# Where a weight chunk's low part is written: beside the raw chunk, or over it

### What does this kernel compute?

```python
def first_block(...):                       # two layers
    for l in range(DEPTH):
        h = rmsnorm(x, norm_pre[l])
        ... = split_cols(h @ w_in[l])
        ...                                 # five branches: recurrence, convolutions, attention
        for n, yb in enumerate((y_hg, y_cf, y_sc, y_at, y_mem)):
            term = jax.nn.sigmoid(h @ w_gate[l, n]) * (yb @ w_branch[l, n])
            merged = term if merged is None else merged + term
        x = x + rmsnorm(merged @ w_out[l], norm_post[l])

def second_block(...):                      # two layers
    for layer in range(DEPTH):
        mix = ...                           # sparse attentions, or stick-breaking attention
        x = layer_norm(DEEPNORM_ALPHA * x + mix, ...)
        ffn = hierarchical_moe(x, ...)      # below
        x = layer_norm(DEEPNORM_ALPHA * x + ffn, ...)

    # hierarchical_moe: combine[s, e] is zero except for two experts of a token
    h = jax.nn.silu(jnp.einsum('sd,edf->sef', xs, w_gate)) * jnp.einsum('sd,edf->sef', xs, w_up)
    return jnp.einsum('sef,efd->sd', h * cs[..., None], w_down)
```

### Which lines change?

The low part of a chunk is written over the raw chunk, in its landing buffer (`ring` and `wL` now share their memory). The two low buffers are thereby given up; there are four landing buffers and three high buffers. In the expert stages, once the gathered tokens are made, the two halves of `XHL` serve as a fifth landing buffer and a fourth high buffer; the fifth landing buffer (it lies in `work` and `XHL`) is not used by the last two experts, the fourth high one is. A landing buffer is now held until the last matmul of its chunk and is loaded anew only then; before, it was loaded anew after the split. Buffers are picked oldest first. The order in which each engine does its work is not changed.

```diff
-RING = 3
+RING = 4
+HIGHS = 3
...
-        ring = sb("ring", [P, RING, KT * CW])
...
-        wH, wL = (sb(name, [P, 2, KT * CW], F32R) for name in ("wH", "wL"))
...
+        ring, = beneath(("ring", [P, RING, KT * CW]))
+        wL = sb("wL", [P, RING, KT * CW], F32R)
+        wH = sb("wH", [P, HIGHS, KT * CW], F32R)
...
-        split_slot, split_prev, cast_by_scalar = [], [], []
-        slot_user, slot_order = [None] * 4, [0, 1, 2, 3]
+        raw_slot, raw_prev, high_slot, high_prev, cast_by_scalar = [], [], [], [], []
+        SPARE, GATE_HIGH = RING, HIGHS + 1
+        raw_user, raw_order = [None] * (RING + 1), list(range(RING + 1))
+        high_user, high_order = [None] * (HIGHS + 2), list(range(HIGHS + 2))
...
-            return landed[i % RING], 16 * sum(len(c[0]) for c in chunks[i % RING:i + 1:RING])
+            mine = [c for c, slot in zip(chunks[:i + 1], raw_slot) if slot == raw_slot[i]]
+            return landed[raw_slot[i]], 16 * sum(len(c[0]) for c in mine)
...
+        def oldest(order, slots):
+
+            slot = min(slots, key=order.index)
+            order.remove(slot)
+            order.append(slot)
+            return slot
+
+        def new_chunk(parts, last_item, n, width, spare):
+
+            slot = oldest(raw_order, range(RING + 1 if spare else RING))
+            chunks.append((parts, last_item, n, width))
+            raw_slot.append(slot)
+            raw_prev.append(raw_user[slot])
+            raw_user[slot] = last_item
+            return slot
+
+        def raw_tile(i):
+            return ring[:, raw_slot[i], :] if raw_slot[i] < RING else work[:, 0:KT * CW]
+
+        def low_tile(i):
+            return wL[:, raw_slot[i], :] if raw_slot[i] < RING else XHL[:, 0, :]
+
+        def high_tile(n):
+
+            if high_slot[n] == GATE_HIGH:
+                return hsR[:, 0, 0, 0:3 * NSA_H * KT]
+            return wH[:, high_slot[n], :] if high_slot[n] < HIGHS else XHL[:, 1, :]
+
         def next_chunk(pe, parts, last_item):
 
             i = len(chunks)
-            chunks.append((parts, last_item, None, CW))
+            slot = new_chunk(parts, last_item, None, CW, False)
             pe.wait_ge(*landed_at(i))
-            return ring[:, i % RING, :]
-
-        def split_tiles(slot):
-
-            if slot == 3:
-                return tuple(hsR[:, 0, a, 0:3 * NSA_H * KT] for a in range(2))
-            return (wH[:, slot, :], wL[:, slot, :]) if slot < 2 else (XHL[:, 0, :], XHL[:, 1, :])
-
-        def next_split(pe, parts, last_item, width=CW, slots=(0, 1), scalar=False):
+            return ring[:, slot, :]
+
+        def next_split(pe, parts, last_item, width=CW, spare=(False, False), scalar=False, alone=False):
 
             n = len(splits)
             splits.append(len(chunks))
-            chunks.append((parts, last_item, n, width))
-            slot = min(slots, key=slot_order.index)
-            slot_order.remove(slot)
-            slot_order.append(slot)
-            split_slot.append(slot)
-            split_prev.append(slot_user[slot])
+            new_chunk(parts, last_item, n, width, spare[0])
+            slot = GATE_HIGH if alone else oldest(high_order, range(HIGHS + 1 if spare[1] else HIGHS))
+            high_slot.append(slot)
+            high_prev.append(high_user[slot])
             cast_by_scalar.append(scalar)
-            slot_user[slot] = last_item
+            high_user[slot] = last_item
             pe.wait_ge(split_ready, n + 1)
-            return split_tiles(slot)
+            return high_tile(n), low_tile(splits[n])
...
-                        slot_user[2] = ("gx", l, hi - 1)
+                        raw_user[SPARE] = high_user[HIGHS] = ("gx", l, hi - 1)
...
-                three = lambda i, part: (0, 1, 2) if i > 2 or (i, part) == (2, 1) else (0, 1)
+                def spare(i, part):
+
+                    turned_in = i > 2 or (i, part) == (2, 1)
+                    return turned_in and i < N_EXP - 2, turned_in
...
-                                        (0, 1, 2) if i else (0, 1), by_scalar("dn", i))
+                                        (0 < i < N_EXP - 2, i > 0), by_scalar("dn", i))
                     noted("dn", i)
-                    assert i < N_EXP - 2 or split_slot[-1] < 2
...
             for i, (parts, _, _, _) in enumerate(chunks):
-                if i >= RING:
-                    _, last_item, n, _ = chunks[i - RING]
-                    if n is None:
-                        sp.wait_ge(*filled_at(last_item))
-                    else:
-                        sp.wait_ge(split_ready, n + 1)
+                if raw_prev[i] is not None:
+                    sp.wait_ge(*done_at(raw_prev[i]))
                 for at, n, src in parts:
                     if isinstance(src, tuple):
                         src = expert_rows(*src)
-                    dst = ring[:, i % RING, :].rearrange("p (k n) -> p k n", k=src.shape[1])
+                    dst = raw_tile(i).rearrange("p (k n) -> p k n", k=src.shape[1])
                     if n is not None:
                         dst = dst[:, :, at:at + n]
-                    sp.dma_start(dst, src).then_inc(landed[i % RING], 16)
+                    sp.dma_start(dst, src).then_inc(landed[raw_slot[i]], 16)
...
-                    eng.wait_ge(*done_at(split_prev[n]))
-                    act(split_tiles(split_slot[n])[0], ring[:, splits[n] % RING, :], ACT.Copy).then_inc(act_high, 1)
+                    eng.wait_ge(*done_at(high_prev[n]))
+                    act(high_tile(n), raw_tile(splits[n]), ACT.Copy).then_inc(act_high, 1)
...
-                    raw_w = cut(ring[:, splits[n] % RING, :])
-                    high, low = map(cut, split_tiles(split_slot[n]))
+                    raw_w, high, low = map(cut, (raw_tile(splits[n]), high_tile(n), low_tile(splits[n])))
                     eng.wait_ge(*landed_at(splits[n]))
                     if cast_by_scalar[n]:
                         eng.wait_ge(act_high, nth(ve, act_high))
                     else:
-                        if split_prev[n] is not None:
-                            eng.wait_ge(*done_at(split_prev[n]))
+                        if high_prev[n] is not None:
+                            eng.wait_ge(*done_at(high_prev[n]))
```

More of the change, by code:

```diff
@@ L219, in build @@
         emptied = [sem(f"bank{i}_emptied") for i in range(8)]
-        landed = [sem(f"chunk{i}_landed") for i in range(RING)]
+        landed = [sem(f"chunk{i}_landed") for i in range(RING + 1)]
         x_loaded = [sem(f"x{t}_loaded") for t in range(T)]
@@ L440, in highs_first, with columns @@
                 return last
-            def columns(key, parts, token_major=False, width=CW, arrivals=None, slots=(0, 1), scalar=False, mid=None):
-                w_h, w_l = (a.rearrange("p (k n) -> p k n", k=KT) for a in next_split(eng, parts, key, width, slots, scalar))
+            def columns(key, parts, token_major=False, width=CW, arrivals=None, spare=(False, False), scalar=False, mid=None):
+                w_h, w_l = (a.rearrange("p (k n) -> p k n", k=KT) for a in next_split(eng, parts, key, width, spare, scalar))
                 ps = open_bank(eng, key)
@@ L724, in _ @@
             columns(("rope", 0), [rows8(w_ab, o_kc, CW)], arrivals=transposed(("xT", 0)))
-            gw_h, gw_l = (a.rearrange("p (k n) -> p k n", k=KT) for a in next_split(eng, [rows8(w_ab, o_ga, 3 * NSA_H)], "gaT", 3 * NSA_H, (3,)))
+            gate_tiles = next_split(eng, [rows8(w_ab, o_ga, 3 * NSA_H)], "gaT", 3 * NSA_H, alone=True)
+            gw_h, gw_l = (a.rearrange("p (k n) -> p k n", k=KT) for a in gate_tiles)
             ps = open_bank(eng, "gaT")
@@ L984, in front @@
                     if dense(i):
-                        columns(("g", l, i), [(0, HID, ("moe_w_gate_2", l, who, 0, KT))], slots=three(i, 0),
+                        columns(("g", l, i), [(0, HID, ("moe_w_gate_2", l, who, 0, KT))], spare=spare(i, 0),
                                 scalar=by_scalar("f1", i), mid=first)
@@ L989, in front @@
                             job()
-                        columns(("u", l, i), [(0, HID, ("moe_w_up_2", l, who, 0, KT))], slots=three(i, 1),
+                        columns(("u", l, i), [(0, HID, ("moe_w_up_2", l, who, 0, KT))], spare=spare(i, 1),
                                 scalar=by_scalar("f2", i), mid=second)
@@ L1002, in front @@
                         w_h, w_l = (a.rearrange("p (k n) -> p k n", k=half) for a in next_split(
-                            eng, parts, (("gu1", l, i), ("gu", l, i))[c], CW, three(i, c), by_scalar(("f1", "f2")[c], i)))
+                            eng, parts, (("gu1", l, i), ("gu", l, i))[c], CW, spare(i, c), by_scalar(("f1", "f2")[c], i)))
                         noted(("f1", "f2")[c], i)
```

### What does the profiler show before the change?

How to read it: one execution, slowest core, us unless ns; L and a number is a source line. 1 busy time by engine, 2 the same in 40 slices (tenths; PEclk the granted TensorE clock), 3 DMA queues, 4 the chain that set the end, 5 groups by cost and what they waited for, 6 DMA issues and landing times.

```text
span 1420.1 us, 22646 instructions
## 1 busy us (share of the span) xinstructions
PE 1345.6 (95%) x9134; PEld 1206.0 (85%) x9134; DVE 1088.1 (77%) x1410; ACT 605.8 (43%) x877; POOL 61.0 (4%) x90
## 2 busy tenths in 40 slices
PE   7999999998999999999999989999989989999997
PEld 6999889996998988997897779888779767888876
DVE  6888797667887898657877795778776688667786
ACT  3534432235243332343215545556631373455664
POOL 1110100003000000000201200000000000000000
PEclk9999999999999999999999999999999999999999
DMA  8535744544554633643652144888846405468882
GB/s 261 179 115 168 259 130 157 167 147 134 162 166 149 206 121 120 197 165 111 206 179 90 49 132 147 270 273 283 292 158 203 151 2 177 138 218 277 286 281 105
DMA packets 194999, 249.65 MB, mean 176 GB/s; under 512 B 5786, under 2 KB 168858, under 8 KB 194896
## 3 DMA queue, kind: packets, MB, share of 16 engines
q1 hardware_dynamic: 189136, 227.66, 49.2%
q0 software_dynamic: 5072, 18.73, 3.8%
q10 hardware_dynamic: 688, 1.82, 0.3%
HBM read 246.09 MB, written 2.10 MB: 175 GB/s over the span
## 4 chain that ended last, share of the span: by engine, by line
PE 64%; DVE 20%; ACT 6%; DMA 5%; issue 3%; POOL 1%; SPq 0%; DVEq 0%; ACTq 0%; POOLq 0%
PE bank L458 34%; PE bank L482 8%; DVE wL L1876 7%; PE bank L1067 4%; PE bank L676 4%; PE bank L1010 4%; DMA ring<-in_moe_w_down 3%; ACT wH L1729 2%; DVE wH L1874 2%; PE bank L1048 2%; DMA ring<-in_w_in 1%; DVE proj L2046 1%; PE bank L508 1%; PE bank L556 1%; DMA ring<-in_moe_w_up 1%
## 5 line engine op out<-in xcount | busy, mean ns | idle before, releaser
L458 PE MATMUL bank<-hH,wH 128*128 128x256 f32 x1648 | 477.5, 290 | 13.4 <-DVE wL L1876 13.4
L1876 DVE TENSOR_TENSOR wL<-ring,wH 128x2048 fp32r<-128x2048 f32 x181 | 415.1, 2293 | 90.1 <-ACT wH L1729 71.2
L458 PE MATMUL bank<-hL,wH 128*128 128x256 f32 x1648 | 466.2, 283 | 0.0
L458 PE MATMUL bank<-hH,wL 128*128 128x256 f32 x1648 | 466.1, 283 | 0.0
L458 PEld LDWEIGHTS bank<-hH,wH 128*128 128x128 f32 x1648 | 315.8, 192 | 24.5 <-DVE wL L1876 19.3
L458 PEld LDWEIGHTS bank<-hL,wH 128*128 128x128 f32 x1648 | 316.0, 192 | 1.1 <-issue 0.2
L458 PEld LDWEIGHTS bank<-hH,wL 128*128 128x128 f32 x1648 | 315.8, 192 | 0.0
L1729 ACT ACTIVATE wH<-ring 128x2048 fp32r<-128x2048 f32 x65 | 124.7, 1918 | 69.6 <-PE bank L1067 18.9
L1874 DVE CAST wH<-ring 128x2048 fp32r<-128x2048 f32 x68 | 83.5, 1228 | 34.2 <-PE bank L458 16.0
L1454 ACT ACTIVATE big<-bank 128x512 f32<-128x512 f32 x40 | 23.9, 598 | 148.3 <-PE bank L458 148.2
L1876 DVE TENSOR_TENSOR XHL<-ring,XHL 128x2048 fp32r<-128x2048 f32 x28 | 64.1, 2291 | 14.9 <-ACT XHL L1729 14.6
(11 more groups left out here) (453 smaller groups left out, 2204.0 us busy)
## 6 DMA issues: line engine op xcount, KB each, us to landing
ring<-in_w_gate SPq DMA_DIRECT2D x40, 1024.0 KB, 5.1
ring<-in_w_in SPq DMA_DIRECT2D x34, 1024.0 KB, 5.6
ring<-in_moe_w_down SPq DMA_DIRECT2D x32, 1024.0 KB, 5.1
ring<-in_moe_w_gate SPq DMA_DIRECT2D x40, 512.0 KB, 3.9
ring<-in_moe_w_up SPq DMA_DIRECT2D x40, 512.0 KB, 4.9
ring<-in_moe_w_gate SPq DMA_DIRECT2D x12, 1024.0 KB, 5.5
ring<-in_moe_w_up SPq DMA_DIRECT2D x12, 1024.0 KB, 5.9
ring<-in_sb_w_in SPq DMA_DIRECT2D x12, 1024.0 KB, 5.1
```

Source lines behind the costliest of these rows:

```text
L458: last = mm(ps[:, m * CW:m * CW + (width if token_major else S)], a, b, start=k == 0 and i == 0, stop=k == KT - 1 and i == 2)
L1876: tt(low, raw_w, high, ALU.subtract).then_inc(split_ready, 1)
```

### What were the times without the change?

| what | before |
|---|---|
| median of three runs | 1421.11 us (1418.48 to 1421.59) |
| the profiled execution's span | 1420.1 us |
| TensorE matmul busy | 1345.6 us (95%) |
| VectorE busy | 1088.1 us (77%) |
| ScalarE busy | 605.8 us (43%) |
| DMA | 249.65 MB, mean 176 GB/s |
| the subtraction that makes low parts | x181 into `wL`, 2293 ns each; x28 into `XHL`, 2291 ns each |

### Faster or slower?

New time over old: 0.9937, so faster.

| what | before | after |
|---|---|---|
| median | 1420.13 us (4 runs) | 1412.15 us (4 runs, 1407.65 to 1413.77) |
| ratio after / before | | 0.9937, 95% interval 0.9920 to 0.9953 |
| span of the profiled execution | 1420.1 us | 1405.9 us |

The changed kernel is faster by 0.63%, 8.0 us between the medians. The profiled execution of it was the fastest of its four, so the two traces differ by 14.2 us, more than the medians do.

The account below looks back on a forecast made before the run. The prediction took TensorE to bound the kernel, with DMA close beneath in the expert stages. It summed 1421.1 - 3 (earlier loads) - 2.5 (added high buffer) = 1415.6, say 1416 us, range 1406 to 1425.

Parts of the forecast that it names:

- Sign and total: Whole kernel: faster, 1416 us, range 1406 to 1425; chance of faster by over 0.2% 0.52, within 0.2% 0.25.
- TensorE bounds the kernel, with the load of weights close beneath in the expert stages: Matmuls fill 95% of the span; in expert stages DMA share 0.85 at 283 GB/s, about 3.7 us per 1 MB chunk.
- Loads over gathered experts are asked for about 4 us earlier: Expert stages, gathered experts: next load asked for about 4 us earlier, with no cast (1.93) and subtraction (2.30) ahead.
- Loads over dense experts are asked for up to about 2 us later: Expert stages, dense experts: next load up to about 2 us later, 5.95 us of matmuls less 1.93 and 2.30.
- The earlier loads are worth 1 to 2 us in each expert stage: Gathered stretches of the two expert stages: TensorE waits 1 to 2 us less in each.
- The added high buffer is worth 2 to 3 us, taken mainly from TensorE's 13.4 us of waits for splits: Casts start a chunk sooner, ScalarE's largest wait being 18.9 us; 2 to 3 us gained, mainly from TensorE's 13.4 us.
- The subtraction in place costs the same 2.30 us: VectorE's subtraction, written over the raw chunk, should cost the same 2.30 us as before.
- The way to the other side: less total depth leaves the queues dry, 1430 us: Expert stages: three gathered runs each lose about 2 us, total about 1430 us; slower by over 0.2% given 0.23.

### Why was the prediction right, and where its sizes were off?

The main cause: a load no longer waits until an older chunk is cast and subtracted, and enough landing buffers are there for it to start in time. It tells most over gathered experts. With the old number of high buffers and the change's landing buffers the kernel took 0.9946 of the time before (1415.6 us); the same kernel with each load held back until the split of the chunk three before it (its cast and subtraction) took 1.0002 (1420.6 us). That one wait is worth the difference, about 0.56%, or 8 us (by the two intervals, 5 to 11 us). In the traces it is 1.9 and 2.2 us in the two expert stages and 0.9 and 1.0 us in the first block, 6.0 us in all. Without the fifth landing buffer the same freedom doesn't pay: that kernel took 1440.5 us. The added high buffer is the smaller part: with the old wait in place it brings 1.0002 down to 0.9985, about 0.17% or 2.4 us. Those two intervals (0.9987 to 1.0016 and 0.9974 to 0.9996) just overlap, but the two kernels were timed side by side ten times each, and their means differ by 2.6 us with a standard error of 0.9. Without the old wait it brings 0.9946 to 0.9937, which the times don't separate.

- *Sign and total.* Forecast 1416 us, faster; measured 1412.15 us, 0.9937.
- *TensorE bounds the kernel, with the load of weights close beneath in the expert stages.* It held. The gathered stretches gained: TensorE was busy 91.68 of 95 us in one of them and is busy 95.00 of 95 now.
- *Loads over gathered experts are asked for about 4 us earlier.* The trace has 1.0, 4.5 and 4.0 us for three such loads, the lead of the stage's start taken off; over all loads of the first expert stage from its first gathered expert on the median is 3.5 us, with single ones from 2.5 us later to 7.9 earlier. About half of it is left against the use of the chunks, as TensorE itself had by then gained 2.3 us more.
- *Loads over dense experts are asked for up to about 2 us later.* Mis-sized, and it did no harm. Two of the first loads of the stage came 18.8 and 11.7 us later, because the fifth landing buffer had first to be given back by the gathering matmuls, and four others 0.8 to 2.5 us later; all the rest came earlier. TensorE kept its lead of 4.5 us meanwhile.
- *The earlier loads are worth 1 to 2 us in each expert stage.* This term was mis-sized. Each stage is 4.8 us shorter in the trace. Of that, 2.6 and 2.5 us are there with the old number of high buffers (195.8 to 193.2 and 191.8 to 189.3), above the 1 to 2 forecast, and the other 2.2 and 2.3 us come with the added high buffer. The forecast gave no working for 1 to 2 us; it had set DMA down as a second limit close beneath (3.7 us for 1 MB, from 283 GB/s). But the stretches now run at 286 and 289 GB/s where they ran at 281 and 277, so DMA was not at its limit there before. Outside the expert stages the forecast gave the loads nothing, and there they brought 0.9 and 1.0 us, in one stretch of each layer of the first block (between the same matmuls, 79.1 and 76.7 us before, 78.2 and 75.7 after): ScalarE's casts waited 16.6 us for `in_w_in` before and 9.2 us after, and with the old wait and the old number of high buffers that row is 20.5 us and both stretches are back at 79.1 and 76.7.

```profile
ACT wH L1439 <- DMA ring<-in_w_in: 16.6, 4, 5.5
```

- *The added high buffer is worth 2 to 3 us, taken mainly from TensorE's 13.4 us of waits for splits.* The size may stand: 2.4 us with the old wait, in the range; on top of the earlier loads not resolved by the times. The place was wrong. The 13.4 us fell to 7.5, but with the old number of high buffers they are at 7.5 too, and with the old wait put back they are at 11.8 with either number of high buffers: it was the earlier loads that shortened this wait. The added buffer acted, in the first expert stage, at the stage's end: before, the cast of the next layer's first chunk waited there 6.8 us for a high buffer and started at 1041.66 us, with the last gathered outputs behind it in ScalarE's order; now it starts at 1031.29 us. The whole 2.2 us of that stage lie behind this point.
- *The subtraction in place costs the same 2.30 us.* It did. The instruction's rows in the kernel after (count: shortest, median, longest ns):

```profile
L1899 DVE TENSOR_TENSOR wL<-ring,wH x175: 2278/2293/2497, 11.8 to 1384.6; 128x2048 fp32r<-128x2048 f32 x175
```

  The median is the 2293 ns of before, with the output in the buffer of one input. The Trainium skill, in "VectorE: DVE Perf Modes", section "The TRN2 errata", gives (N+151)/0.96 ns for an fp32 `tensor_tensor` add; for N = 2048 that is 2291 ns, and this subtraction in the trace agrees with it.
- *The way to the other side: less total depth leaves the queues dry, 1430 us.* It did not come about: DMA moved more per microsecond in the gathered stretches than before, not less. But the other side is close. Without the fifth landing buffer the changed kernel took 1440.5 us, and with three (four in the expert stages) 1474.3 us.

What stays open: the 14.2 us between the two traces are 4.8 + 4.8 + 0.9 + 1.0 = 11.5 us in stretches that the cause and the added high buffer explain, more than the 8.0 us between the medians. Of the other 2.7 us, 1.6 lie near 757 us and 0.7 in the first 50 us, where TensorE ran for some microseconds at the lower clock level before and not after (mean granted clock 0.97 against 1.00 from 750 to 800 us, 0.93 against 1.00 from 0 to 50). The changed kernel's four executions range over 6.1 us, with granted clocks of 0.985 to 0.991, and the traced one had the highest. Such totals go with the clock: of nine executions of the kernel with the old number of high buffers the three at 0.990 to 0.992 took 1410.6 to 1413.7 us and the six at 0.984 to 0.986 took 1414.9 to 1418.6 us. How much of each stage's 4.8 us would be seen in the median execution wasn't measured.

### What carries over to other kernels?

Count buffers by what each one waits for, not by how many there are. A landing buffer that is given back after a conversion ties the next load to the engines that convert. Holding it through the matmuls was better here with so many buffers that the load still starts transfer + conversion ahead of its use (9.2 us against 4 x 2.75 us, an estimate from rows), and with one fewer it was worse: 1440.5 us instead of 1412.2. And the converted side needs enough buffers that conversion (4.2 us) fits into the matmuls of the chunks between: with two pairs in the expert stages, one chunk of 2.75 us between, it did not, and the kernel before took 104 us more, although it had two landing buffers more.

Where engines work in program order, look also at what stands behind a waiting cast: a cast that nobody needed yet held up the outputs behind it for 2.2 us.

### What did the runs show that was not expected?

Waits of TensorE in the expert stages cost more than their own length, as the granted clock falls with them. When the kernel before was given five landing buffers and only two pairs in the expert stages, the first of them had this row (from:to, us, then busy us of TensorE, its weight loads, VectorE, ScalarE, GpSimd; granted clock, DMA share, GB/s):

```profile
858.00:1106.00 248.00, 202.19 (x1027) 168.43 (x1025) 142.20 (x124) 112.02 (x107) 0.00 (x0) 0.93 0.58 195
```

and the kernel before itself, for the same work:

```profile
858.00:1054.00 196.00, 185.55 (x1026) 159.18 (x1026) 141.52 (x124) 112.05 (x107) 0.00 (x0) 1.00 0.73 242
```

A mean of 0.93 of full speed means 14% of 248 us, some 35 us, at the lower level (1.2 instead of 2.4 GHz). TensorE's idle time grew from 10.5 to 45.8 us, that is by 35 us, and its busy time by 16.6 us for the same matmuls: about a third of the 52 us added is the clock. In the changed kernel TensorE was busy 94.96 and 95.00 us in two gathered stretches of 95 us, and both ran at 1.00.
